# Decayed keys of a gated linear attention transposed in 32x32 blocks on VectorE; a store and a load asked for behind the second u weight tile

## What was changed

The 256 transposes of TensorE and the copies of ScalarE behind them are taken out. VectorE turns each head's decayed keys in 32x32 blocks within their places (`kT`), and 16 copies of 32 partitions per pass put the blocks where they belong in `kptm`, four after each decayed query. The steps of the final norm that stood between keys and queries go behind them (four at once). One signal `kt` per pass takes the place of four. In the queue of loads, the store of block p-2 and the load of block p+1 are asked for behind the loads up to u1 rather than behind va1.

```diff
-        def k_transposed(p, s):
-            b = bank("kt_mm", (p, s), ("kt", p, s))
...
-            for h in range(4):
-                ins = e.transpose(ps[b][:].bitcast(BF16)[:, 128 * h:128 * h + 128], kp(h)[:, tok(s)], ident[:])
-            ins.then_inc(*S.up("kt_mm", p, s))
         def kv(p, s):
-            e.wait_ge(*S.at("kt", p, s))
+            e.wait_ge(*S.at("kt", p))
...
             tok_pair(p, hi, 0, ("vb0", "vb1"), "vb_mm", "vb")
             scores(p, 0)
-            k_transposed(p, 0)
             scores(p, 1)
-            k_transposed(p, 1)
             tok_pair(p, hi, 1, ("vb0", "vb1"), "vb_mm", "vb")
-            k_transposed(p, 2)
             kv(p, 0)
             scores(p, 2)
-            k_transposed(p, 3)
...
-        def k_copy(p, s):
-            e.wait_ge(*S.at("kt_mm", p, s))
-            e.copy(out=kptm[:, :, s, :], in_=ps[S.get("bank", "kt_mm", p, s)][:].bitcast(BF16)[:, 0:512].rearrange(
-                "p (h n) -> p h n", h=4)).then_inc(*S.up("kt", p, s))
...
+        def key_blocks(p, h):
+            e.wait_ge(*S.at("k_dec", p, h))
+            e.transpose(out=kT[:, h, :], in_=kp(h)).then_inc(*S.up("k_blocks", p, h))
+
+        def key_rows(p, b):
+            for a in range(4):
+                if b == 0 and a == 0:
+                    e.wait_ge(*S.at("k_blocks", p, 3))
+                ins = e.tensor_copy(
+                    out=kptm[32 * b:32 * b + 32, :, :, 32 * a:32 * a + 32],
+                    in_=kT[32 * a:32 * a + 32, :, :].rearrange("p h (s t) -> p h s t", s=4)[:, :, :, 32 * b:32 * b + 32])
+            if b == 3:
+                ins.then_inc(*S.up("kt", p))
...
                 e.tensor_tensor(out=kp(h), in0=ps[S.get("bank", "k_mm", p, h)][:], in1=E2(h), op=ALU.mult).then_inc(
                     *S.up("k_dec", p, h))
-                if not early:
-                    step()
+                key_blocks(p, h)
             for h in range(4):
...
                                        op0=ALU.mult, op1=ALU.mult).then_inc(*S.up("q_dec", p, h))
-                if not early:
-                    step()
-            step(1 if early else 2)
+                key_rows(p, h)
+            step(1 if early else 4)
             score_mask(p, 0)
             score_mask(p, 1)
...
             load_to(p, "mw", MW["va1"])
+            load_to(p, "mw", MW["u1"])
             if p >= 2:
                 store_y(p - 2)
                 if p < LAST:
                     load_x(p + 1)
-            load_to(p, "mw", MW["u1"])
```

More of the change, by code:

```diff
@@ L136, in write_program @@
     kptm = sb("kptm", (128, 4, 4, 128), BF16)
+    kT = sb("kT", (128, 4, T), BF16)
     EE = sb("EE", (128, 8192), BF16)
@@ L151, in write_program @@
     ones_b = sb("ones_b", (128, 128), BF16)
-    ident = sb("ident", (128, 128), BF16)
     smask = sb("smask", (128, T), BF16)
@@ L371, in scores @@
             ins.then_inc(*S.up("sc_mm", p, s))
-        def k_transposed(p, s):
-            b = bank("kt_mm", (p, s), ("kt", p, s))
-            e.wait_ge(*S.at("k_dec", p, 3))
-            if p == 0:
-                e.wait_ge(*S.at("ident"))
-            for h in range(4):
-                ins = e.transpose(ps[b][:].bitcast(BF16)[:, 128 * h:128 * h + 128], kp(h)[:, tok(s)], ident[:])
-            ins.then_inc(*S.up("kt_mm", p, s))
         def kv(p, s):
-            e.wait_ge(*S.at("kt", p, s))
+            e.wait_ge(*S.at("kt", p))
             for hp in range(2):
@@ L832, in scalar_program @@
             vb(p, 0, 1)
-            k_copy(p, 0)
-            k_copy(p, 1)
             next(fill, None)
@@ L838, in scalar_program @@
             vb(p, 1, 1)
-            k_copy(p, 2)
-            k_copy(p, 3)
             next(fill, None)
@@ L1224, in constants @@
             e.tensor_copy(out=mask1[:], in_=u_st)
-            e.tensor_copy(out=ident[:, 0:1], in_=u_st[:, 0:1])
-            e.tensor_tensor(out=ident[:, 1:128], in0=u_st[:, 1:128], in1=u_st[:, 0:127], op=ALU.subtract).then_inc(
-                *S.up("ident"))
             e.tensor_scalar(out=hgh, in0=cols[:, CN_HG:CN_HG + 8], scalar1=0.5, scalar2=None, op0=ALU.mult).then_inc(
```

## The program it belongs to

```python
x = x + 0.5 * _swiglu(_rmsnorm(x, ffn1_norm[l]), ffn1_w_in[l], ffn1_w_out[l])
h = _rmsnorm(x, mix_norm[l])
z = h @ w_in[l]
u_a, v_a, q_b, k_b, v_b, r_b, alr_b, g = _split(z, IN_SIZES)
gate_a, gate_b = jnp.split(jax.nn.sigmoid(g + b_gate[l]), 2, axis=-1)
y_a = _gmlp_mixer(u_a, v_a, ...) @ w_proj_a[l]
y_b = _gla_mixer(q_b, k_b, v_b, r_b, alr_b, ...) @ w_proj_b[l]
x = x + (gate_a * y_a + gate_b * y_b) @ w_o[l]
x = x + 0.5 * _swiglu(_rmsnorm(x, ffn2_norm[l]), ffn2_w_in[l], ffn2_w_out[l])
return _rmsnorm(x, final_norm)

# in _gla_mixer, per head and chunk of tokens:
#   decayed keys k_st = kh * exp(b_last - bcum), kept key-major (128 keys x tokens) by the projection
state = dn[..., None] * state + jnp.einsum('bhjk,bhjv->bhkv', kn, vn)   # contracts over tokens j
```

## Baseline

| what | value |
|---|---|
| time, three runs | 6109.88, 6595.81 and 7043.35 us (median 6595.81) |
| profiled execution | 6109.79 us, span 6108.1 us on its slowest core |
| granted TensorE clock, all cores | 0.997 to 0.998 |
| PE busy | 6026.3 us, 99% |
| DVE busy | 2851.3 us, 47% |
| ACT busy | 1684.5 us, 28% |
| POOL busy | 316.1 us, 5% |
| chain that ended last | PE 95%, DMA 1%, DVE 1%, issue 1% |
| DMA | 1001.40 MB, mean 164 GB/s |

### One profiled run, no edit

How to read it: one execution, slowest core, us unless ns; L and a number is a source line. 1 busy time by engine, 2 the same in 40 slices (tenths; PEclk the granted TensorE clock), 3 DMA queues, 4 the chain that set the end, 5 groups by cost and what they waited for, 6 DMA issues and landing times.

```text
span 6108.1 us, 87087 instructions; the slowest of 8 cores (6089.7 to 6108.1 us)
## 1 busy us (share of the span) xinstructions
PE 6026.3 (99%) x29283; PEld 2809.4 (46%) x29872; DVE 2851.3 (47%) x4796; ACT 1684.5 (28%) x2784; POOL 316.1 (5%) x376
## 2 busy tenths in 40 slices
PE   8999999999999999999999999999999999999999
PEld 3444444444444444444444444444444444444444
DVE  5466454452534526345263453634536344363543
ACT  2134241231412314133141321413223132231321
POOL 0010000000000000000000000000000000000000
PEclk9999999999999999999999999999999999999999
DMA  8998864454545445454454544545445454445444
GB/s 196 160 173 180 182 189 145 168 170 145 180 152 172 159 147 178 155 171 159 148 182 155 170 156 147 182 153 171 153 153 175 158 178 146 158 162 169 163 145 152
DMA packets 163129, 1001.40 MB, mean 164 GB/s; under 512 B 18136, under 2 KB 20440, under 8 KB 72592
## 3 DMA queue, kind: packets, MB, share of 16 engines
q1 hardware_dynamic: 152512, 927.52, 45.0%
q0 software_dynamic: 8064, 53.48, 6.7%
q10 hardware_dynamic: 2128, 14.80, 0.7%
HBM read 998.23 MB, written 89.24 MB: 178 GB/s over the span
## 4 chain that ended last, share of the span: by engine, by line
PE 95%; DMA 1%; DVE 1%; issue 1%; ACT 0%; SPq 0%; POOL 0%; DVEq 0%; ACTq 0%; POOLq 0%
PE ps L285 54%; PE ps L545 18%; PE ps L398 7%; PE ps L521 4%; PE ps L499 4%; PE ps L493 3%; PE ps L434 2%; PE ps L334 1%; PE ps L389 0%; PE ps L411 0%; PE ps L412 0%; PE ps L475 0%; DMA sb_ring<-s_mw 0%; DMA sb_ring<-s_f2i 0%; PE ps L379 0%
## 5 line engine op out<-in xcount | busy, mean ns | idle before, releaser
L285 PE MATMUL ps<-sb_h,sb_ring 128*128 128x512 bf16 x15091 | 3386.1, 379 | 26.5 <-DMA sb_ring<-s_f2i 5.1
L285 PEld LDWEIGHTS ps<-sb_h,sb_ring 128*128 128x128 bf16 x15424 | 1498.7, 98 | 1775.8 <-issue 25.0
L545 PE MATMUL ps<-sb_Bt,sb_ring 128*128 128x512 bf16 x4916 | 1086.8, 379 | 5.4 <-issue 0.2
L1073 DVE TENSOR_TENSOR sb_Bt<-ps,sb_ta 128x512 bf16<-128x512 f32 x638 | 440.4, 690 | 1298.6 <-PE ps L285 1298.5
L764 ACT ACTIVATE sb_ta<-ps 128x512 f32<-128x512 f32 x638 | 381.0, 597 | 1945.9 <-PE ps L285 1945.9
L545 PEld LDWEIGHTS ps<-sb_Bt,sb_ring 128*128 128x128 bf16 x5016 | 488.4, 98 | 594.4 <-issue 9.1
L1067 DVE SCALAR_TENSOR_TENSOR sb_x<-ps,sb_x 128x512 f32<-128x512 f32 x356 | 245.3, 690 | 629.3 <-PE ps L545 504.5
L955 DVE TENSOR_TENSOR sb_acc<-sb_acc,sb_tq 128x512 f32<-128x512 f32 x437 | 301.0, 689 | 405.5 <-ACT sb_tq L660 403.6
L398 PE MATMUL ps<-sb_ring,sb_h 128*128 128x512 bf16 x1988 | 453.8, 380 | 7.7 <-DMA sb_ring<-s_mw 4.4
L660 ACT ACTIVATE sb_tq<-sb_x 128x512 f32<-128x512 f32 x437 | 261.0, 622 | 596.0 <-DVE sb_x L1067 431.5
L757 ACT ACTIVATE sb_ta<-ps,sb_small 128x512 f32<-128x512 f32 x256 | 175.8, 687 | 592.7 <-PE ps L285 465.8
(11 more groups left out here) (158 smaller groups left out, 3621.7 us busy)
## 6 DMA issues: line engine op xcount, KB each, us to landing
sb_ring<-s_mw SPq DMA_DIRECT2D x320, 1024.0 KB, 5.9
sb_ring<-s_f2i SPq DMA_DIRECT2D x176, 1024.0 KB, 5.5
sb_ring<-s_f1i SPq DMA_DIRECT2D x143, 1024.0 KB, 6.1
sb_ring<-s_f2o SPq DMA_DIRECT2D x128, 704.0 KB, 4.1
sb_ring<-s_f1o SPq DMA_DIRECT2D x104, 704.0 KB, 4.1
y<-sb_x SPq DMA_DIRECT2D x60, 512.0 KB, 4.5
sb_x<-x SPq DMA_DIRECT2D x56, 512.0 KB, 7.0
s_mw<-w_mix POOLq DMA_DIRECT2D x20, 1024.0 KB, 17.8
```

What stands on the lines that cost most here:

```text
L285: ins = e.matmul(out, W[:, kc, cs], rhs(kc), start=kc == 0, stop=kc == n - 1)
L545: ins = e.matmul(ps[b][:], W[:, kc, :], Bt[:, kc, :], start=kc == 0, stop=kc == NF - 1)
L1073: e.tensor_tensor(out=Bt[:, c, :], in0=ps[S.get("bank", "fb_mm", f, blk, c)][:], in1=ta[:, S.get("ta", "f", f, blk, c), :], op=ALU.mult).t ...
```

## Forecast, written ahead of the run

The prediction took TensorE to bound the kernel, busy for 99% of the span. From 6110 us before, it subtracted 14 for the removed transposes and added 2 for slips: 6098 us, range 6082 to 6122.

## Measured

New time over old: 1.0124, so slower.

The kernel got slower: ratio 1.0124 to the kernel before, 95% interval 1.0095 to 1.0153. Its executions took 6180.11, 6186.34 and 6189.84 us, against 6109.57 and 6109.88 us before.

What follows compares the result with a forecast made beforehand.

Steps and rivals of the forecast that it cites:

- the moved store: Queue of loads: the store, now behind the second u tile, should cost nothing, its data being needed a stage later.
- Taking the transposes off TensorE: TensorE, per pass: four groups of four transposes removed at about 0.22 us each, saving 14.1 us over 16 passes.
- The VectorE work: VectorE, per pass: four block transposes at about 0.70 us and 16 copies at 0.285 us add 7.4 us and fit.
- the fourth decayed query: VectorE, before the scores: ready near 3094, 2 us before the first scores need it.
- the named way to a slower time: VectorE copies taking twice 0.285 us: fourth query about 1.1 us late per pass, 18 us against 14 gained, 6114 us.
- The slips allowed for at 2 us: Whole kernel: some gain may slip and the first two passes are tighter, so 2 us is taken off the gain.
- the postponed work of the final norm: VectorE, after the state product's result is taken at 3101.34: this work fits in the idle time before 3114.08.

## Looking back

### Why the prediction was wrong

**What was forecast and what came.** The forecast was 6098 us, 12 us faster than 6110; measured were 6180 to 6190 us, ratio 1.0124 (1.0095 to 1.0153).

**The main cause.** ScalarE writes the head scales to DRAM (8 KB) and reads them back as a broadcast to all partitions (1 MB). With the store of y and the load of x asked for behind the u weights, the load of x (2 MB) and the weight tiles queued behind it reach the 16 DMA engines just as the head scales make this way. In one pass of the profile the broadcast was issued 5.28 us after the write and took 9.31 us, while the DMA engines were 90 to 100% busy; before, it was issued 2.56 us after the write and took 4.7 us. TensorE then waits at four places from the attention outputs to the gates for 69.7 us in all, before 8.6. Three runs show it: with only the store and the load moved, and the transposes left on TensorE, the kernel took 6193.82 us against 6106.24; with the change whole but the store and the load two weight tiles earlier, it took 6097.21; with the change whole and the load of x cut to 3% of its size, 6098.9. The share of x itself and that of the weight tiles held back behind it are not told apart: in the pass looked at, x had landed 2 us before the broadcast was issued, and three tiles of 1 MB lay beside the broadcast.

**The step that failed.** The prediction said of the moved store that "all of its data is needed a stage later, so it should cost nothing", and put this term at 0; the load of x, which moves with the store, it did not name. The term measured 87.6 us (the store and the load moved alone: 6193.82 against 6106.24). The argument asks only who needs the data of the moved transfers, and for that it is right: TensorE had no wait for x, and VectorE waited 2.5 us for it in all, 1.4 before. It doesn't ask what else crosses the DMA engines at the new time. The broadcast was in the profile before, 14 issues of 1 MB in ScalarE's queue with 5.1 us to landing and VectorE waiting for it for 1.3 us in all: nearly no slack, and not looked at. The Trainium skill says in "DMA: Bandwidth & Descriptors", under "Issuing engines are not separate DMA queues", that transfers started by different engines run on the same 16 DMA engines and interleave. The runs agree: a queue of ScalarE's own did not shield the broadcast (7.8 us in the median against 5.1).

**The clock took a further share.** The added waits are 69.7 - 8.6 = 61.1 us, less 14.4 gained makes 46.7; the spans differ by 76.7. Most of the remaining 30 us is clock: after a hole of 3.56 us in TensorE's stream (3189.23 to 3192.79) the 16 matmuls that came next took 5.30 us, where 16 in a full stream take 3.62. The granted clock of that stretch was 0.66, so for part of it the array ran at 1.2 rather than 2.4 GHz:

```profile
3193.00:3198.00 5.00, 5.00 (x17) 1.97 (x16) 4.79 (x8) 0.69 (x1) 0.00 (x0) 0.66 0.10 41
```

Here 1.7 us were lost behind a hole of 3.56 us. The clock fell to half in this way in twelve passes, and in the kernel before not once between 724 and 6100 us. Over the run the mean clock went from 0.997 to 0.993, 0.4% of 6185 or 25 us as an estimate. With the store and load earlier it was 0.997 again. "TensorE: Matmul & The Clock Gate" of the Trainium skill, "Part 1: The HAM clock gate", says that an idle array is throttled to half rate and activity releases it; this trace agrees: the granted clock was 0.50 from 3193.5 to 3196.5, behind the hole, and 1.00 again from 3198, after TensorE had been busy since 3192.79.

**What held.** Taking the transposes off TensorE was put at 14.1 us: the stretch from the first key product to the first attention output is 0.90 us shorter (1.9 us in the first pass), at least 14.4 us in 16 passes. The VectorE work was put at 7.4 us per pass: four transposes at 0.71 and 16 copies at about 0.29 us make 7.5, and the fourth decayed query was ready 2 us before the scores, as forecast. The copies, in runs of 32 elements, took 0.285 us in the median, as forecast, so the named way to a slower time (copies at twice that) played no part. The slips allowed for at 2 us were 3.7 (attention outputs waiting for a bank from VectorE, 4.1 us before and 7.8 with the store early). With the store and the load placed as in the run of 6097.21 us, the time lands on the forecast of 6098, in part by luck: the kernel before took 6106.24 on that chip and not 6110, so the gain was 9 us where 12 was forecast, and not clear of the interval (ratio 0.9947 to 1.0028). That says how good the terms for the engines were, not that the change was judged rightly.

**The two parts hang together.** The transposes alone, with the store and the load in their old place, took 6169.6 us (ratio 1.0118): the final norm ends later on VectorE, the queue stands at the store for it, and TensorE waits 55.3 us for the weight tiles behind it. The prediction held that the postponed work of the final norm fits in VectorE's idle time. On VectorE that was nearly so: the norm ended 13 us later in the pass (35.4 us after the first key product, before 22.2), and the statistics behind it began 1.6 us later (36.7 us after it, before 35.1). It left out that the store waits for that work, and the weight tiles in the queue for the store.

### What to carry to other kernels

Before a large transfer is moved, list the transfers with little slack, of every issuing engine, and look whether the new time falls on them, or that of the loads queued behind it: here the store and the 2 MB load, moved alone, cost 87.6 us, about six times the 14.4 us that the change gained on TensorE. A store that waits for late data and stands in an in-order queue has a window: not so early that the loads behind it wait, not so late that it collides. And a hole in a dense TensorE stream can cost more than its length (1.7 us on top of 3.56 here), so such a wait should be priced with the clock that follows it.

### What was not expected of the hardware

- A store of y took 4.5 us in the median to land in the kernel before and 3.0 us with the transposes moved alone, but 11.7 us when issued right behind two weight tiles of 1 MB, and 9.9 behind the two r tiles.
- The block transpose on VectorE takes 0.71 us for 128x512 in bf16, the same as the 0.706 us in f32, while the copies of 32x512 in bf16 take 0.29 us each even in runs of 32 elements.
- The write of 8 KB to DRAM was delayed as well: its broadcast could be issued 5.45 us after it in the median, beside the end of the load of x and two weight tiles, and 2.21 us after it in the kernel before. This small transfer was not spared by its size.
